# Query, key and value projections of a hybrid decoder layer as products of 512 columns

## The diff under test

The tokens' high and low parts lie side by side in one tensor `x_both`; the conv result `ycT` moves to the place where the low part was. A query or key unit multiplies the high weights by high and low tokens in one product of 512 columns (high into the first half of a bank, low into the second), and the low weights by the high tokens in one of 256 columns, added to the first half. A unit takes two banks; ScalarE copies the high half to `qk`, and VectorE adds the other half (`add_query_or_key`). The two value pieces are cut into both buffers at once and multiplied as one unit of 48 products of 512 columns. Each half of a piece waits for its high and low parts together, and its buffer half is released on its own by `s_first`, at half of the unit. The loops over the groups on ScalarE and VectorE are unrolled.

```diff
-        xT_hi = nc.alloc_sbuf_tensor_at("xT_hi", [P, DC, T], F32R, offset=xT_at)
-        xT_lo = nc.alloc_sbuf_tensor_at("xT_lo", [P, DC, T], F32R, offset=ring_at + 5 * SLOT_N * 4 + 2048 * 4)
+        x_both = nc.alloc_sbuf_tensor_at("x_both", [P, 2, DC, T], F32R, offset=xT_at)
+        xT_hi, xT_lo = x_both[:, 0, :, :], x_both[:, 1, :, :]
...
+        HALVES_A = ((0, 0), (1, 0), (0, 1), (1, 1)) + tuple((n, half) for n in range(2, 6) for half in range(2))
...
+            def query_or_key(g, n):
+
+                pe.wait_ge(s_qk, 4 * g + n + 3)
+                for half in range(2):
+                    pe.wait_ge(s_hi, 12 * g + nth(n, half))
+                    pe.wait_ge(s_lo, 12 * g + nth(n, half))
+                    for j in range(2):
+                        b, js = 2 + 2 * (n % 2) + j, slice(j * P, (j + 1) * P)
+                        for c in range(4 * half, 4 * half + 4):
+                            nc.tensor.matmul(bank(b), cut[:, n % 2, 0, c, js], x_both[:, :, c, :],
+                                             start=(c == 0), stop=False, skip_group_check=True)
+                            last = nc.tensor.matmul(bank(b, 0, T), cut[:, n % 2, 1, c, js], x_both[:, 0, c, :],
+                                                    start=False, stop=(c == DC - 1), skip_group_check=True)
+                    last.then_inc(s_unit if half else s_first, 1)
+
+            def values(g):
+
+                pe.wait_ge(s_evac, 2 * g + 2)
+                for half in range(2):
+                    pe.wait_ge(s_hi, 12 * g + nth(5, half))
+                    pe.wait_ge(s_lo, 12 * g + nth(5, half))
+                    for j in range(2):
+                        for c in range(4 * half, 4 * half + 4):
+                            for wp, xp in PARTS:
+                                last = nc.tensor.matmul(bank(j), x_both[:, xp, c, j * P:(j + 1) * P], cut[:, :, wp, c, :],
+                                                        start=(c == 0 and wp + xp == 0), stop=(c == DC - 1 and wp == 1))
+                        if half:
+                            last.then_inc(s_unit, 1)
+                    if half == 0:
+                        last.then_inc(s_first, 1)
+
             def group(g):
 
-                for n in range(6):
-                    pe.wait_ge(s_evac, 6 * g + n + 1)
-                    project_cut(n % 2, n % 2, n < 4, 12 * g + 2 * n).then_inc(s_unit, 1)
+                for n in range(4):
+                    query_or_key(g, n)
+                values(g)
...
+            def high_a(g, n, half):
+
+                if half == 0:
+                    act.wait_ge(s_land[n], 16 * (g + 1))
+                    if g or n > 1:
+                        act.wait_ge(s_first, 5 * g + max(n - 1, 0))
+                else:
+                    act.wait_ge(s_unit, 2 + 6 * g + max(n - 1, 0))
+                cs = slice(4 * half, 4 * half + 4)
+                nc.scalar.copy(cut[:, n % 2, 0, cs, :], land[n][:, cs, :]).then_inc(s_hi, 1)
+
+            def copy_query_or_key(g, n):
+
+                act.wait_ge(s_unit, 2 + 6 * g + n + 1)
+                nc.scalar.copy(qk[:, n // 2, g, 2 * (n % 2):2 * (n % 2) + 2, :], two_banks(n)[:, :, 0:T]).then_inc(s_qk_high, 1)
+
+            for g in range(GROUPS):
+                high_a(g, 0, 0)
+                high_a(g, 1, 0)
+                high_a(g, 0, 1)
+                if g:
+                    copy_values(g - 1)
+                high_a(g, 1, 1)
+                for n in range(2, 6):
+                    high_a(g, n, 0)
+                    copy_query_or_key(g, n - 2)
+                    high_a(g, n, 1)
...
+            def add_query_or_key(g, n):
+
+                dve.wait_ge(s_qk_high, 4 * g + n + 1)
+                dst = qk[:, n // 2, g, 2 * (n % 2):2 * (n % 2) + 2, :]
+                nc.vector.tensor_tensor(dst, two_banks(n)[:, :, T:2 * T], dst, ALU.add).then_inc(s_qk, 1)
+
+            for g in range(GROUPS):
+                for n, half in HALVES_A[:4]:
+                    low_a(g, n, half)
+                for n in range(2, 6):
+                    low_a(g, n, 0)
+                    add_query_or_key(g, n - 2)
+                    low_a(g, n, 1)
```

More of the change, by code:

```diff
@@ L131, in build @@
         xT_at = nc.sbuf_base - DC * T * 4
-        ycT = sb("ycT", [P, DC, T])
+        x_low = sb("x_low", [P, DC, T])
         qk = sb("qk", [P, 2, GROUPS, PAIRS, T])
@@ L176, in build @@
         mixT = flat_qk[:, TT * D:TT * D + DC * T].rearrange("p (c t) -> p c t", c=DC)
-        memT = ring[:, 5 * SLOT_N + 2048:6 * SLOT_N].rearrange("p (c t) -> p c t", c=DC)
+        ycT = memT = ring[:, 5 * SLOT_N + 2048:6 * SLOT_N].rearrange("p (c t) -> p c t", c=DC)
         def parts_at(name, chunks, hi_at, lo_at):
@@ L188, in build @@
         x2_part = parts_at("x2", DC, xT_at, xT_at + DC * T * 4)
-        x2 = ycT[:, :, :]
+        x2 = x_low[:, :, :]
         flat_v = v[:, :, :, :].rearrange("p g a n -> p (g a n)")
@@ L279, in build @@
         s_unit, s_evac = sem("projection_ready"), sem("projection_copied")
+        s_qk_high, s_qk, s_first = sem("qk_of_high_rows_copied"), sem("qk_added"), sem("first_half_used_up")
         s_score, s_scread = sem("scores_ready"), sem("scores_read")
@@ L312, in build, with two_banks, nth @@
         UNITS_B = UNITS_A + 5 * PAIRS
-        COPIED_B = 2 + UNITS_A + 4 * PAIRS
+        EVAC_A = 2 * GROUPS
+        COPIED_B = 2 + EVAC_A + 4 * PAIRS
+        HALVES_A = ((0, 0), (1, 0), (0, 1), (1, 1)) + tuple((n, half) for n in range(2, 6) for half in range(2))
+        def two_banks(n):
+            return ps[:, (2 + 2 * (n % 2)) * 512:(4 + 2 * (n % 2)) * 512].rearrange("p (j t) -> p j t", j=2)
+        def nth(n, half):
+            return HALVES_A.index((n, half)) + 1
         U_ATTN = UNITS_B
@@ L408, in _ @@
                 for n in range(6):
-                    sp.wait_ge(s_lo, 2 * (6 * g + n) + 2)
+                    sp.wait_ge(s_lo, 12 * g + nth(n, 1))
                     sp.dma_start(land[n], w_in_q[bass.ds(6 * g + 6 + n, 1)].rearrange("q p c n -> p (q c) n"))\
@@ L418, in load_pieces @@
                     sp.dma_start(land[n], src.rearrange("q p c n -> p (q c) n")).then_inc(s_land[n], 16)
-            load_pieces(0, lambda n: 2 * (6 * GROUPS - 6 + n) + 2)
+            load_pieces(0, lambda n: 12 * (GROUPS - 1) + nth(n, 1))
             with sp.Fori(0, PAIRS - 1) as i:
@@ L596, in unit @@
                 elif n == 3:
-                    pe.wait_ge(s_evac, 2 + UNITS_A + 4 * i + 2)
+                    pe.wait_ge(s_evac, 2 + EVAC_A + 4 * i + 2)
                 else:
-                    pe.wait_ge(s_evac, 2 + UNITS_A + 4 * i - 1 + n)
+                    pe.wait_ge(s_evac, 2 + EVAC_A + 4 * i - 1 + n)
                 project_cut(k, k, True, 2 * (UNITS_A + 5 * i + n)).then_inc(s_unit, 1)
-            pe.wait_ge(s_evac, 2 + UNITS_A - 2)
+            pe.wait_ge(s_qk, 4 + 4 * GROUPS)
             for i in range(PAIRS):
@@ L901, in _, with copy_values @@
             two = "p (a t) -> p a t"
[L903 to L912, removed]
+            def copy_values(g):
+                for j in range(2):
+                    act.wait_ge(s_unit, 2 + 6 * g + 5 + j)
+                    nc.scalar.copy(v[:, g, j, :], bank(j)).then_inc(s_evac, 1)
             act.dma_start(g_mix, io["norm_mix"].rearrange("(a d) -> a d", a=1).to_broadcast([P, D])).then_inc(s_gmix, 16)
@@ L931, in high @@
                     nc.scalar.copy(cut[:, k, 0, cs, :], src[:, cs, :]).then_inc(s_hi, 1)
[L933 to L940, removed]
+            def high_a(g, n, half):
[21 more added lines that the diff above has]
+                    high_a(g, n, 1)
+            high_a(GROUPS, 0, 0)
+            high_a(GROUPS, 0, 1)
+            copy_values(GROUPS - 1)
             def exps(i, u):
@@ L1172, in low, with low_a @@
                                             ALU.subtract).then_inc(s_lo, 1)
[L1175 to L1178, removed]
+            dve.nop().then_inc(s_qk, 4)
+            def low_a(g, n, half):
+                cs = slice(4 * half, 4 * half + 4)
+                dve.wait_ge(s_hi, 12 * g + (nth(n, half) if g < GROUPS else half + 1))
+                nc.vector.tensor_tensor(cut[:, n % 2, 1, cs, :], land[n][:, cs, :], cut[:, n % 2, 0, cs, :].bitcast(F32),
+                                        ALU.subtract).then_inc(s_lo, 1)
+            def add_query_or_key(g, n):
[9 more added lines that the diff above has]
+                    low_a(g, n, 1)
+            low_a(GROUPS, 0, 0)
+            low_a(GROUPS, 0, 1)
             def soft(i, u):
@@ L1226, in _ @@
                 dve.wait_ge(s_unit, 2 + UNITS_A + 5 * i + 3)
-                dve.wait_ge(s_evac, 2 + UNITS_A + 4 * i + 2)
+                dve.wait_ge(s_evac, 2 + EVAC_A + 4 * i + 2)
                 nc.vector.tensor_tensor(conv_z[:, :, CONV_K - 1:], bank(q).rearrange("p (a t) -> p a t", a=2),
```

## The program it belongs to

```python
u = rms_norm(h, norm_mix[l])
proj = u @ w_in                                   # [256, 1024] @ [1024, 4608 + 3072]
attn_cols, conv_cols = proj[..., :ATTN_COLS], proj[..., ATTN_COLS:]
for g, (window, dil) in enumerate(ATTN_GROUPS):   # three groups
    cols = attn_cols[..., g * 3 * ATTN_WIDTH:(g + 1) * 3 * ATTN_WIDTH]
    cols = cols.reshape(B, S, 3, ATTN_HEADS, HEAD_DIM)
    o, lse = dilated_window_attention(cols[:, :, 0], cols[:, :, 1], cols[:, :, 2], window, dil, slopes)
...
h = h + hybrid_mixer(...)
h = h + memory_cross_attention(...)
h = h + moe_ffn(...)                              # 32 experts, 12 MB of weights each
return rms_norm(h, norm_final)
```

## The kernel as it stood

| what | value |
|---|---|
| median of 3 runs | 1319.84 us (1317.85 to 1322.77) |
| profiled execution, its own time | 1322.65 us |
| profiled execution, span | 1320.9 us |
| TensorE products busy | 1244.2 us, 94% |
| TensorE weight loads busy | 685.7 us, 52% |
| VectorE busy | 396.8 us, 30% |
| ScalarE busy | 272.6 us, 21% |
| products of line 542, from first to last | 15.5 to 352.4 us |
| products with the values' weights moving (`ps<-cut,xT_hi`) | 40.9 to 119.8 us |
| HBM traffic over the span | 354 GB/s |

### Profiler output for the unedited kernel

One profiled execution on the slowest core, in us unless ns is written; L12 is line 12 of the kernel. 1 busy time (PEld: TensorE's weight loads), 2 busy tenths in 40 slices (PEclk: granted clock), 3 DMA queues, 4 the chain that ended last, 5 costly groups with the idle time before them and its releaser, 6 DMA issues.

```text
span 1320.9 us, 16976 instructions
## 1 busy us (share of the span) xinstructions
PE 1244.2 (94%) x7202; PEld 685.7 (52%) x7202; DVE 396.8 (30%) x623; ACT 272.6 (21%) x397; POOL 8.1 (1%) x25
## 2 busy tenths in 40 slices
PE   6999999999999999999999999999998999999986
PEld 6999999999863333334333333333333333333332
DVE  4445666676542112112121121121111111211112
ACT  4445555654430101001010010000000000100001
POOL 0000000100000000000000000000000000000000
PEclk9999999999999999999999999999999999999999
DMA  9754444486677999999999999999999999999995
GB/s 324 230 183 142 160 160 142 144 274 221 262 314 278 396 428 428 427 428 428 429 429 428 428 429 429 429 429 429 428 428 429 428 429 429 429 429 429 429 427 233
DMA packets 87133, 467.97 MB, mean 354 GB/s; under 512 B 5708, under 2 KB 59156, under 8 KB 62516
## 3 DMA queue, kind: packets, MB, share of 16 engines
q1 hardware_dynamic: 86484, 465.66, 86.4%
q0 software_dynamic: 464, 1.18, 0.3%
q10 hardware_dynamic: 144, 0.52, 0.1%
HBM read 466.30 MB, written 1.05 MB: 354 GB/s over the span
## 4 chain that ended last, share of the span: by engine, by line
PE 61%; DMA 32%; DVE 4%; ACT 1%; issue 1%; DVEq 0%; SPq 0%
PE ps L792 29%; PE ps L542 22%; DMA ring<-in_w_exp_up 13%; DMA ring<-in_w_exp_gate 13%; DMA slot<-in_w_exp_up 3%; DMA slot<-in_w_exp_gate 3%; PE ps L761 2%; PE ps L838 1%; DVE gates L1452 1%; PE ps L695 1%; DVE xg L1432 1%; ACT gates L1093 1%; PE ps L629 1%; PE ps L783 1%; PE ps L568 1%
## 5 line engine op out<-in xcount | busy, mean ns | idle before, releaser
L792 PE MATMUL ps<-ring,xg 128*64 128x512 f32 x1520 | 343.9, 597 | 21.9 <-DMA ring<-in_w_exp_gate 17.2
L792 PEld LDWEIGHTS ps<-ring,xg 128*64 128x64 f32 x1520 | 102.4, 136 | 232.1 <-issue 181.9
L542 PE MATMUL ps<-xT_hi,cut 128*128 128x256 f32 x1024 | 187.0, 283 | 2.8 <-DVE xT_lo L1163 2.8
L792 PE MATMUL ps<-ring,gates 128*64 128x512 f32 x768 | 171.5, 595 | 11.0 <-ACT gates L1093 11.0
L542 PEld LDWEIGHTS ps<-xT_hi,cut 128*128 128x128 f32 x1024 | 159.4, 190 | 4.3 <-ACT cut L931 3.2
L1171 DVE TENSOR_TENSOR cut<-ring,cut 128x1024 fp32r<-128x1024 f32 x108 | 127.4, 1222 | 101.1 <-ACT cut L931 101.0
L542 PE MATMUL ps<-xT_lo,cut 128*128 128x256 f32 x512 | 128.4, 283 | 0.0
L1091 ACT ACTIVATE gates<-gates 128x512 f32<-128x512 f32 x32 | 20.2, 632 | 484.8 <-DVE gates L1448 484.8
L931 ACT CAST cut<-ring 128x1024 fp32r<-128x1024 f32 x108 | 107.8, 1049 | 58.0 <-PE ps L542 57.0
L792 PEld LDWEIGHTS ps<-ring,gates 128*64 128x64 f32 x768 | 53.3, 137 | 112.4 <-issue 95.7
L542 PEld LDWEIGHTS ps<-xT_lo,cut 128*128 128x128 f32 x512 | 97.7, 191 | 0.0
(11 more groups left out here) (236 smaller groups left out, 1146.1 us busy)
## 6 DMA issues: line engine op xcount, KB each, us to landing
ring<-in_w_exp_up SPq DMA_DIRECT2D x49, 2048.0 KB, 35.4
ring<-in_w_exp_down SPq DMA_DIRECT2D x48, 2048.0 KB, 34.5
ring<-in_w_exp_gate SPq DMA_DIRECT2D x46, 2048.0 KB, 33.0
ring<-in_w_in SPq DMA_DIRECT2D x30, 1024.0 KB, 5.2
qk<-in_w_exp_gate SPq DMA_DIRECT2D x9, 2048.0 KB, 32.9
slot<-in_w_exp_up SPq DMA_DIRECT2D x8, 2048.0 KB, 34.2
qk<-in_w_exp_down SPq DMA_DIRECT2D x8, 2048.0 KB, 33.2
slot<-in_w_exp_down SPq DMA_DIRECT2D x8, 2048.0 KB, 35.3
```

The costliest lines, as they stand in the source:

```text
L542: last = nc.tensor.matmul(bank(b, j * T, T), s_, m_, start=(c == 0 and wp + xp == 0), stop=(c == DC - 1 and wp == 1))
L792: last = nc.tensor.matmul(bank(b)[half * SLOTS:(half + 1) * SLOTS, :], w0(part, j), row(s, j)[:, half * 512:(half + 1) * 512], start=(bias ...
```

## Timing with the edit

Change in run time: +0.21%.

| what | before | after |
|---|---|---|
| median | 1321.75 us (16 runs, 1317.85 to 1324.17) | 1324.68 us (16 runs, 1321.9 to 1325.75) |
| ratio after / before | | 1.0021 (95% interval 1.0012 to 1.0029) |
| profiled execution: time, span | 1322.65 us, 1320.9 us | 1325.17 us, 1323.3 us |
| TensorE products busy, count | 1244.2 us, 7202 | 1242.5 us, 6866 |
| VectorE busy | 396.8 us | 406.0 us |

The kernel became slower by 2.9 us, 0.2%: small, but its interval leaves out 1. TensorE issues 336 products fewer, as it should, and is busy for 1.7 us less.

The account below looks back on a forecast made before the run. TensorE alone was taken to set the pace where the change acts. Joins -4.4, hidden weight loads -1, later start +0.6 and hand-over stalls +0.5 gave about -4.3 us: 1315.5 us, 1311.5 to 1320 in 8 of 10 cases.

Parts of the forecast that it names:

- the later stages only follow: Behind the group stage: later stages follow and expert loads wait on their units, so the gain of about 4.3 us reaches the end.
- A join saves about 13 ns, and 336 of them 4.4 us: Group stage: two 256-column products cost 233 ns, one of 512 about 220 ns; 336 joins save 4.4 us.
- 1 us more for hidden weight loads: Group stage: the 192 products left narrow may hide weight loads behind wide neighbours, up to 2 us, counted as 1 us.
- My price of 220 ns for 512 columns: Expert stage: 32 products of 512 columns took 7.02 and 7.09 us, about 220 ns each, applied to the group stage's joins.
- The later start: Start of the group stage: the first unit waits for its low part until 16.15 instead of 15.53 us, 0.6 us lost.
- The hand-over by halves fits: Group stage: refilling a half takes about 2.6 us against half a unit of 2.7 us; 0.5 us allowed where it doesn't fit.
- the strongest way to a slower kernel: Group stage: half-sized hand-over too slow in all 15 units, some 0.6 us each beyond the gain; kernel ends near 1324 us.

## Looking back

### Why the prediction was wrong

I forecast 1315.5 us, some 4.3 us faster than the 1319.84 us of the first three runs. The kernel took 1324.68 us where the kernel before, over 16 runs, took 1321.75: 2.9 us slower (ratio 1.0021, 1.0012 to 1.0029).

**The main cause of the outcome is a wait at the end of the group stage that I did not look for.** The value unit now uses both weight buffers to its last product. The next piece's second half can only be cut after it, and VectorE's copy of the turned vectors, on which the first attention scores wait, stands behind that cut. TensorE idled for 2.6 us, its granted clock fell to half, and the scores took 3.90 us instead of 2.16: 4.3 us in all. With the copy moved ahead of the cut, the kernel ran at 0.9996 of before (0.9978 to 1.0014) in place of 1.0021. Such a wait put alone into the kernel before, 3.1 us long, made it 5.3 us slower (1.0044, 1.0018 to 1.0070). I had checked each hand-over inside the stage, but said of what follows it only that "the later stages only follow". That step failed.

**"A join saves about 13 ns, and 336 of them 4.4 us", with 1 us more for hidden weight loads: wrong by nearly all of it.** The units of the stage, from the copy of the first to the end of the last, took 95.3 us after and 95.7 before. With the wide products made narrow again in the new order they took 95.5, so the 336 joins made 0.2 us. In a value unit a join saved 6 to 8 ns, 1.0 us over the three groups. In a query or key unit a wide and a narrow product took 353 ns together; three narrow ones took the same in two groups and 340 ns in the third, for a reason that is open, and that took 0.8 us back. The 1 us for weight loads hidden behind a wide neighbour did not come either: before, three narrow products took 350 ns. My price of 220 ns for 512 columns was read from the expert stage, whose products have float32 operands, weights 64 columns wide and alternating halves of the output; and the 32 entries that I counted there as products are records of 16 products, two for each. For fp32r products, sets of 48 extra products put into the kernel measured 227 to 230 ns, with weights of 64 or of 128 columns and with the moving columns in one block or two. A price carried over from rows of another kind was worth more, on paper, than the change had to give. Even at the ideal 213 ns (512 columns at 2.4 GHz) the 336 joins would have brought 6.7 us, half a per cent.

The Trainium skill, page "TensorE: Matmul & The Clock Gate", section "Wait — 56ns, not 53.3ns?", puts products back to back at N/1.2 ns on the slow clock and N/2.4 plus 2.5 ns on the fast one. On the slow clock the trace of after agrees: a product of 512 and one of 256 columns took 0.64 us together. On the fast one the fp32r products here took 227 to 230 ns for 512 columns where the rule gives 216, and the measurement decides. By the rule a join is worth 2.5 ns, an estimate of 0.8 us for 336; the runs showed 0.2 us.

**The later start: right.** I said that the first unit would have to wait for the low part of its first half and lose 0.6 us. TensorE started at 16.23 us instead of 15.53.

**The hand-over by halves fits: right.** I allowed 0.5 us for small stalls. From the first product of the stage to its last TensorE waited for nothing; the only waits between 10 and 130 us are the one ahead of that first product and the one on the copy of the turned vectors. So the side I named as the strongest way to a slower kernel, a hand-over too slow in every unit, is not how it became slower.

**Not foreseen: a small gain from the places.** The change moves the tokens' low part beside the high part and the convolution result to where the low part was. This swap alone, in the kernel before, shortened each of the four attention rounds from 34.69 to 34.30 us, 1.5 us in all, though the time of that kernel (0.9990, 0.9976 to 1.0004) doesn't set it apart from before. It also brought the units of the group stage to 95.0 us from 95.7, so the 0.4 us gained there in the kernel after may be the swap's as well. In the kernel after the rounds hide a third of the loss.

Taken together, with the luck of the clock at the start left out: 0.4 us gained in the units, 0.7 lost at the start, 2.6 + 1.7 lost at the end of the stage, 1.5 won back: 3.1 us slower, against 2.9 measured. So near a match is in part luck: the sum ends with the attention rounds at 260 us, and in the expert stage the two profiles moved a further 0.9 us apart, which it leaves out.

### What to carry to other kernels

When a change lets a unit hold a buffer longer, follow not only the next unit but also everything that stands behind the refill in each engine's order: a small copy that has nothing to do with it can become what TensorE waits for, and the gap of 2.6 us here cost the slow clock as well. A price per instruction holds for its own type and stage; before multiplying it by some hundred, find a row of the same type, and count how many records the trace has for one product of the program. And where TensorE is full, joining products without removing columns has little to give: ask first what the columns alone would cost.

### What the runs showed of the hardware that I had not expected

- fp32r products at the full clock took 227 to 230 ns for 512 columns and 113 to 120 ns for 256, where the columns alone are 213 and 107 ns; weights of 64 columns in place of 128 made the wide one no cheaper.
- The float32 products of the expert stage (512 columns) have two records each in the trace, at about 220 ns a record.
- TensorE idled for 2.6 us after 102 us of steady work, and the granted clock then went to 0.50 for about 3 us. With 3.1 us of idle in another kernel it did the same. In the one the clock fell 0.2 us after work had begun again, in the other some 0.3 us before.
- At the start of the stage the full clock came at about 19 us in one execution and at about 22 us in another whose TensorE program is the same. Two profiles can differ by over 1 us through this alone.
- The pace of the same narrow fp32r products isn't fixed. With the places of two tensors swapped the attention rounds took 34.30 us in place of 34.69. And within one execution, at the full clock and with nothing changed in program or places, a unit of 48 took 5.44 us in one group and 5.65 in the next. No run shows why.
